# Zero products refitted to TensorE's waits between stages, and VectorE's first weight rests moved, in a two-layer hybrid trunk

**Profiler page.** One profiled execution on the slowest core, in us unless ns is written; L12 is line 12 of the kernel. 1 busy time (PEld: TensorE's weight loads), 2 busy tenths in 40 slices (PEclk: granted clock), 3 DMA queues, 4 the chain that ended last, 5 costly groups with the idle time before them and its releaser, 6 DMA issues.

```text
span 1468.8 us, 17337 instructions
## 1 busy us (share of the span) xinstructions
PE 1429.7 (97%) x6956; PEld 1175.8 (80%) x6956; DVE 1233.4 (84%) x1240; ACT 883.3 (60%) x803; POOL 87.6 (6%) x89
## 2 busy tenths in 40 slices
PE   8998999998999999999999999999999999999997
PEld 6676999996677778888888888888888888888875
DVE  6986566643786699999999999999999999999997
ACT  4165334332244567777777777777777777677764
POOL 1410000002320200000000000000000000001000
PEclk9999999999999899999999999999999999999999
DMA  9334655551202799999999999999999999999992
GB/s 376 108 96 192 223 194 179 191 194 35 84 30 90 266 423 370 380 394 372 368 388 394 356 387 401 363 376 398 360 380 401 374 375 389 386 367 382 422 362 80
DMA packets 70773, 437.13 MB, mean 298 GB/s; under 512 B 7408, under 2 KB 15632, under 8 KB 20256
## 3 DMA queue, kind: packets, MB, share of 16 engines
q1 hardware_dynamic: 67616, 425.42, 75.3%
q10 hardware_dynamic: 1728, 6.29, 1.1%
q0 software_dynamic: 1344, 4.26, 0.7%
HBM read 424.90 MB, written 11.04 MB: 297 GB/s over the span
## 4 chain that ended last, share of the span: by engine, by line
PE 62%; issue 29%; DVE 4%; POOL 2%; DMA 1%; ACT 1%; SPq 0%; POOLq 0%; DVEq 0%; ACTq 0%
PE bank L891 36%; PE bank L865 18%; PE bank L543 3%; PE bank L924 1%; DMA CST<-consts 1%; POOL SCR L1341 1%; DVE SCR L1549 1%; PE bank L586 1%; ACT WH L1236 1%; DVE SCR L1560 0%; POOL RSTD L1330 0%; PE bank L550 0%; DVE WL L1831 0%; PE bank L854 0%; PE bank L601 0%
## 5 line engine op out<-in xcount | busy, mean ns | idle before, releaser
L1831 DVE TENSOR_TENSOR WL<-RING,WH 128x2048 fp32r<-128x2048 f32 x335 | 765.9, 2289 | 54.7 <-ACT WH L1236 44.4
L1236 ACT CAST WH<-RING 128x2048 fp32r<-128x2048 f32 x336 | 641.4, 1910 | 254.1 <-PE bank L891 191.6
L891 PE MATMUL bank<-WH,XGH 128*128 128x512 f32 x896 | 360.3, 402 | 0.8 <-DVE WL L1831 0.8
L891 PE MATMUL bank<-WH,XGL 128*128 128x512 f32 x896 | 350.6, 391 | 0.0
L891 PE MATMUL bank<-WL,XGH 128*128 128x512 f32 x896 | 348.8, 389 | 0.0
L891 PEld LDWEIGHTS bank<-WH,XGL 128*128 128x128 f32 x896 | 168.1, 188 | 37.3
L891 PEld LDWEIGHTS bank<-WL,XGH 128*128 128x128 f32 x896 | 168.7, 188 | 32.0
L891 PEld LDWEIGHTS bank<-WH,XGH 128*128 128x128 f32 x896 | 168.2, 188 | 32.3 <-DVE WL L1831 1.2
L865 PE MATMUL bank<-WH,ATH 128*128 128x512 f32 x448 | 138.6, 390 | 0.3 <-DVE ATL L1826 0.3
L865 PE MATMUL bank<-WL,ATH 128*128 128x512 f32 x448 | 138.3, 389 | 0.0
L865 PE MATMUL bank<-WH,ATL 128*128 128x512 f32 x448 | 138.3, 389 | 0.0
(11 more groups left out here) (269 smaller groups left out, 1482.7 us busy)
## 6 DMA issues: line engine op xcount, KB each, us to landing
RING<-w_moe SPq DMA_DIRECT2D x336, 1024.0 KB, 6.7
RING<-w_trunk SPq DMA_DIRECT2D x57, 1024.0 KB, 4.9
xg_scratch<-CST SPq DMA_DIRECT2D x8, 512.0 KB, 6.1
XT<-xg_scratch SPq DMA_DIRECT2D x7, 512.0 KB, 7.6
y_scratch<-YE ACTq DMA_DIRECT2D x7, 512.0 KB, 6.1
GB<-g_post ACTq DMA_DIRECT2D x4, 512.0 KB, 5.0
PAR<-params SPq DMA_DIRECT2D x1, 1920.0 KB, 13.0
CST<-consts SPq DMA_DIRECT2D x1, 1028.0 KB, 14.9
```

What stands on the lines that cost most here:

```text
L891: t = nc.tensor.matmul(bank[u % 2][0:SLOTS, :], x_[:, kt, :], w_[:, k, :], start=kt == 0 and o == 0, stop=kt == KT - 1 and o == 2)
L1236: nc.scalar.copy(WH[:, (n - 1) % NSPLIT, :], RING[:, (BASE_MOE + n - 1) % NSLOT, :]).then_inc(wh_done, 1)
L1831: TT(WL[:, (n - 1) % NSPLIT, :], RING[:, (BASE_MOE + n - 1) % NSLOT, :], WH[:, (n - 1) % NSPLIT, :].bitcast(F32), ALU.subtract).then_inc(s ...
```

**Old kernel.**

| what | value |
|---|---|
| median of 3 runs | 1470.41 us (1469.08 to 1470.71) |
| the profiled execution | 1470.73 us, its span 1468.8 us |
| TensorE busy | 1429.7 us, 97% of the span |
| VectorE, ScalarE, GpSimd busy | 84%, 60%, 6% |
| mean granted TensorE clock | 0.988 |
| granted clock, 100 to 150 us and 150 to 170 us | 0.96 and 0.94 |
| granted clock, 340 to 350 us and 350 to 360 us | 0.85 and 0.81 |
| granted clock, 480 to 490, 490 to 500, 500 to 510 us | 0.84, 0.50, 0.97 |

**Task.**

```python
for i in range(DEPTH):
    h = rmsnorm(x, norm_mix_pre[i])
    proj = h @ w_in[i]
    ...
    x = x + rmsnorm(mixed @ w_out[i], norm_mix_post[i])
    h = rmsnorm(x, norm_ffn_pre[i])
    if i % 2 == 0:
        f = swiglu(h, ffn_w_gate[j], ffn_w_up[j], ffn_w_down[j])
    else:
        f = moe_swiglu(h, moe_router[j], moe_w_gate[j], moe_w_up[j], moe_w_down[j])
    x = x + rmsnorm(f, norm_ffn_post[i])
```

**Patch.** Four zero products ahead of the turn of a mixer's input become eight of half the width in layer 0 and fifteen in layer 1; layer 1 gets four more between its two blocks. In the dense part, two half products come before the turn, twelve instead of five full ones between the blocks, and two after it. Before the experts two full ones become four half ones; between the blocks thirteen half ones stand for five full ones; after the router's product five half ones stand for three. VectorE does rest 0 of the dense part in two halves, around the addition to X of block 1, and rest 1 after HTL. In the first expert the first half of XGL comes ahead of rest 2.

```diff
-            def norm_transpose(i, between=None):
+            def fill(halves):
+
+                for n in range(halves):
+                    zero_bank(5 + n % 2, T)
+
+            def norm_transpose(i, halves=0):
 
                 for b in range(TB):
-                    if b and between:
-                        between()
+                    if b:
+                        if i == 2:
+                            for _ in range(halves):
+                                zero_bank(5, T)
+                        else:
+                            fill(halves)
                     pe.wait_ge(xn_done, TB * i + b + 1)
...
             def mixer(l):
                 base = BASE_MIX[l]
-                for _ in range(4):
-                    zero_bank(0)
-                norm_transpose(2 * l)
+                for _ in range(15 if l else 8):
+                    zero_bank(0, T)
+                norm_transpose(2 * l, 4 * l)
...
             def dense():
-                norm_transpose(1, lambda: [zero_bank(5 + n % 2) for n in range(5)])
+                fill(2)
+                norm_transpose(1, 12)
+                fill(2)
...
                 t.then_inc(lg_ps, 1)
-                for n in range(3):
-                    zero_bank(5 + n % 2, T)
+                fill(5)
                 pe.wait_ge(sel_done, 1)
...
             def experts():
-                for n in range(2):
-                    zero_bank(5 + n)
-                norm_transpose(3, lambda: [zero_bank(5 + n % 2) for n in range(5)])
+                fill(4)
+                norm_transpose(3, 13)
                 routing()
...
                 for post, _, b in boundary[i]:
                     if post:
                         gain_out(i, b)
+                        if b and meanwhile:
+                            meanwhile(0)
                         add_out(i, b, TMP)
+                        if b and meanwhile:
+                            meanwhile(1)
                     else:
                         norm_rows(i + 1, b)
-                if meanwhile:
-                    meanwhile()
...
-                between(0, lambda: rest(0))
-                rest(1)
+                def first_rest(h):
+
+                    dve.wait_ge(dh_done, 1)
+                    at = slice(h * SLAB // 2, (h + 1) * SLAB // 2)
+                    t = TT(WL[:, 0, at], RING[:, BASE_DENSE % NSLOT, at], WH[:, 0, at].bitcast(F32), ALU.subtract)
+                    if h:
+                        t.then_inc(slabs_used, 1)
+
+                between(0, first_rest)
                 gain = par(0, "g_ffn")
...
-                for m in range(2, DENSE_SLABS):
+                for m in range(1, DENSE_SLABS):
                     rest(m)
...
                 gates()
+                gathered(0, 0, 0, 0)
                 rest_part(0, 2)
-                gathered(0, 0, 0, 0)
                 gathered(0, 0, 1, 1)
```

**Predicted.** The prediction took TensorE to bound the kernel, waiting for the norm chain at three joints: 4 us at the dense joint, 2.5 at the mixer joint and 2 in the routing sum to 8.5 us, so 1462 us, range 1457 to 1467.

**Effect.** Run time went down by 0.57%.

The kernel with the change took 1462.61 us (median of 5 runs, 1460.27 to 1463.79); the kernel before, beside it, 1470.66 us (1469.08 to 1472.48). The ratio is 0.9943 with a 95% interval of 0.9929 to 0.9958: 8.05 us less. The profiled execution has a span of 1460.7 us against 1468.8.

A forecast was written before the change was run, and what follows sets the result against it.

The forecast's parts named there:

- The first dense product sooner: Dense joint: the first product starts about 3 us sooner with VectorE's rests moved, less about 1 us from GpSimd's slowed root.
- The clock behind it: Dense joint: a shorter wait keeps products 0.12 us apart instead of 0.21 at half clock, about 2 us won.
- The joint ahead of layer 1's mixer: Mixer joint: fills ending just before XN keep the clock for the second turn and 32 projection instructions, 2.5 us won.
- The routing: Router's product 2 us shorter, five fills delaying position sums by 1.9; clock partly kept and XGL sooner, 2 us net.
- XGL first: Routing, first expert: the first XGL was expected a little sooner, inside the 2 us net, without its own size.
- The strongest way to a slower kernel: Clock falls ahead of the fills, which outlast their waits: some 14 us added, less 3 from the rests, 1481 us; slower 0.03.

**Why the prediction was right in its total and too low in one of its parts.**

The prediction said 1462 us, and the kernel took 1462.61. The main cause of the gain is TensorE's clock at three joints between stages, where shorter waits keep it at or near 2.4 GHz (granted clock 1) instead of 1.2 GHz (0.5), together with the moved VectorE work in two of them. The profile shows it in prices of the same instructions: the 32 projection instructions of layer 1 went from 8.87 to 7.14 us, and the granted clock from 340 to 360 us from 0.85 and 0.81 to 1.00; the router's product went from 5.70 to 3.88 us, and the stretch at half clock that begins there from 13.6 us in length to 3.4. By the stages of the profiles, the clock accounts for about 6.8 us (1.90 in the dense part, 2.38 at the joint ahead of layer 1's mixer, 2.5 in the routing) and VectorE's order for 3.4 (1.99 ahead of the first dense product, 1.4 in the first expert). What keeps the clock up in the dense part is not the zero products by themselves: it took them and the moved rests.

- **The first dense product sooner: right.** The prediction had 3 us less VectorE work before HTL, minus about 1 us of delay in GpSimd. From the second turn to the first dense product it was 5.28 us before and 2.37 after, 2.9 us less, and from the first turn to the second 0.9 us more. From the mixer's drain to the first dense product it was 18.45 us before and 16.46 after, 2.0 us less, and exactly that in a kernel with the moved rests and the old zero products (16.46), nothing of it in one with the new zero products and VectorE's old order (18.44). The delay is in the trace: GpSimd's small sum took 1.08 us beside a half rest of 1.21 us, and 0.30 us in the kernel with the zero products alone, where VectorE did nothing then; the next one took 0.45 us, beside the end of the second half rest. By the Trainium skill, SBUF — State Buffer, section on the two separate sides, a VectorE instruction with two SBUF inputs that starts ahead of a GpSimd instruction that reads SBUF holds the port pair that they share until it is done. The trace agrees: the half rests ended at 141.69 and 145.09 us and the sums at 141.86 and 145.25.
- **The clock behind it: right in size, and it needs both halves of the change.** About 2 us were predicted, and the dense part took 1.90 us less. Neither half does it: with the zero products alone the wait for HTL was 3.32 us, with the rests alone the waits were 2.00 and 1.28 us around the second turn, and in both the products fell to 0.21 us apart and the dense part took only about 0.55 us less. With both, waits of 1.12 and 0.41 us are left and the products stay 0.12 us apart. It is so in all four profiles with both halves and in none of the other four. The Trainium skill, TensorE: Matmul & The Clock Gate, section on what is actually happening, says that the clock is set by how busy TensorE has lately been; these three kernels agree, as only the one with the shortest waits kept it.
- **The joint ahead of layer 1's mixer: right, and it is the zero products' alone.** With fills cut to the waits the second turn and the projection were to run at full clock. 2.5 us predicted, 2.38 measured (23.02 to 20.64), 20.64 too with the zero products alone, 22.95 without them.
- **The routing: wrong in size.** The term was 2 us net and measured 3.95. Its two priced parts, 2 us won on the router's product and 1.9 us lost to the fills, cancel; the 2 us net were left to a clock kept for part of the way and to XGL coming sooner, neither of them priced. The term counted on a delay of up to 1.9 us from five zero products at half clock; they ran partly at full clock (3.92 us for ten instructions) and held up the position sums by 0.26 us (selection ready at 488.14, sums at 488.40). With three instead of five the routing took 28.26 us instead of 28.37, so they are not needed either. Up to the position sums the routing won 1.00 us; the other 2.95 lie in what follows, which the term had not priced: the position sums up to the gather went from 3.15 to 1.73 us, and from the gather to the first expert product it was 5.12 us before and 3.59 after. The half clock lasted 13.6 us before and 10.2 in the kernel with the moved rests and the old zero products, and 3.4 us in five of the six profiles with the new ones (10.2 in the sixth), so here the zero products' share is shown less firmly than at the other joints. The router's product, at 3.88 us, came as predicted (3.5 to 4).
- **XGL first: called a small help, in fact 1.4 us.** The prediction let the rests XGL of the gathered tokens come "a little sooner" by doing them ahead of rest 2. With rest 2 put back first the routing took 29.81 us instead of 28.37. In the kernel before that order cost nothing: the gather was slow, and XGH was ready only after the rest had ended at 500.62. With the faster gather XGH was ready at 493.94, and the rest held XGL up until 495.40. A faster gather turned a harmless order into a wait; here too the two parts of the change add up to more than each alone.
- **The total.** Predicted were 8.5 us less, measured 8.05. The three joints and what follows them gave 9.8 us in the two profiles; the two mixers, which the prediction took as unchanged, together took 1.7 us more, and the spans differ by 8.1. The 2 us that the routing's term was too low were thus nearly offset by what no term stood for. In the mixers the clock dips to half for 3 to 7 us in some stretches; in the profile after one lies between 61 and 68 us, in the profile before one near 403 us. That the total came out nearer than its parts was luck.

The strongest way to a slower kernel, fills at half clock that outlast their waits, did not happen: the clock did not fall ahead of them. Thirty instructions of zero products ahead of layer 1's mixer took 6.64 us where half clock would have made it 14.5, and TensorE still waited 0.17 us behind them.

**What to carry to other kernels.**

Price the clock by the same instruction elsewhere in the trace: a group that costs 1.97 us at one place and 1.09 at another shows what a wait in front of it has cost, and a fill cut to the idle time gave that back here with at most 0.26 us of delay behind it. Where two waits lie close together, shortening one may win little and both much more (0.55 us each against 1.90 in the dense part), so judge such halves together. When a stage gets faster, look again at the order of the work beside it: a move that was free before cost 1.4 us afterwards.

**What was not expected.**

- The half rest of 1.21 us beside GpSimd's chain stretched a sum over one column from 0.30 to 1.08 us, and the second half rest the next one to 0.45. From the first turn to the second of the dense joint it was 6.47 us before and 7.39 after, so hiding VectorE's work in that gap cost 0.9 of the 2.9 us it won.
- The stretch at half clock in the routing does not always have the same length. It was 3.4 us in five of the six profiles with the new zero products, and 10.2 us in the sixth, the one with the new zero products alone. There the gather took 5.84 us, against 3.84 in the kernel that differs from it only in XGL coming ahead of rest 2; that order acts only after the gather has begun. What decides between the two lengths stays open.
- A dip of the clock between 61 and 68 us lengthened mixer 0 in all five profiles with the dense part's moved rests, and in none of the three without (129.13 to 129.79 us), though the instructions up to it are the same but for the first zero products, and the change acts only 70 us later. It lasted 6.9 us in the profile after and about 3.4 us in the other four (mixer 0 130.90 to 132.72 us in all; in the one of 132.41 us, 1.4 us had been lost before 56 us). The first zero products are ruled out, as dips came with the old and with the new ones. In all eight profiles, with the dip or without, TensorE had just waited 1.74 or 1.75 us for VectorE near 60 us, so that wait does not decide it. Layer 1's mixer has such a dip in five of the eight profiles too, the kernel before and two without the moved rests among them, and there it does not follow the change. Whether the one in mixer 0 is chance in eight executions or has a cause stays open.
- The spread of one kernel is of the size of the gain: 31 runs of the kernel before went from 1465.32 to 1474.82 us, and it goes with the clock. The four shortest had a mean granted clock of 0.991 to 0.993, the four longest 0.984 to 0.987.
